# A layer of a hybrid decoder on one core: the sixteen best of 112 rank pairs, laid in 128 places, in place of all 256

## The chip, the core and the metric

The kernel runs on one core of a Trainium2 chip. TensorE (PE) multiplies matrices, VectorE (DVE) and ScalarE (ACT) work element by element, GpSimd (POOL) does so too and issues gathers by index, SyncE (SP) issues loads and stores. The engines run their own instruction streams and wait for one another by semaphores. The metric is the device time of one execution in microseconds (us).

## The reference

One layer for 1024 prompt tokens and 32 sample tokens: three mixers, then PEER, a layer of 16384 single-neuron experts with eight heads. What matters here is how PEER picks its experts. Each head has two score vectors of 128 per token; of each the sixteen best are taken, all 256 sums of one from each are formed, and the sixteen best sums name the experts.

```
v1, i1 = lax.top_k(s1, P_TOPK)
v2, i2 = lax.top_k(s2, P_TOPK)
cand = (v1[..., :, None] + v2[..., None, :]).reshape(P_BLOCK, P_HEADS, P_TOPK * P_TOPK)
cidx = (i1[..., :, None] * P_NKEYS + i2[..., None, :]).reshape(P_BLOCK, P_HEADS, P_TOPK * P_TOPK)
sc, sel = lax.top_k(cand, P_TOPK)
eidx = jnp.take_along_axis(cidx, sel, axis=-1)
gate = jax.nn.softmax(sc, axis=-1)
```

Both lists are sorted, so the sum of ranks i and j (from 0) has at least (i+1)(j+1)-1 others that are no smaller, and can be among the sixteen best only where (i+1)(j+1) is at most 16.

## The kernel before

The tokens are worked in two groups: a, three tiles of 128 tokens, and b, five tiles and one of 32 rows. Each goes through the mixers and then through `choose_experts` (called in `build`). After group a has chosen, its experts' rows are fetched and summed as "row jobs" spread over all later stages: GpSimd gathers one row per token (`gather_rows`, L2218) into a ring of six buffers, VectorE uses it (`row_job`: L2247 a product with its sum, L2249 a scaled add), and a gather into a buffer waits for the row job six before it.

In `choose_experts` each head has two halves, s = 0 and 1, and slot n = 2h+s. TensorE makes the queries (products of `w_q`) and the scores of slot n (L1775); ScalarE copies them to `sc` (L1835), two slots ahead at most. For group b TensorE also does 112 products with `u` between the slots; each of these and of the query products needs its weights split in two parts, which GpSimd does (L1793), in its queue between the gathers. Group a has no row jobs and no `u` products in this stage.

VectorE does `best16` on the scores of each half: over all tiles MAX8, then the indices, then the found values are replaced, MAX8 and indices again (L1902 to L1918, five instructions a tile). After half 1 it forms the sums in `cand` (L1932, 256 a tile), does `best16` on them, subtracts the maximum (L1945), splits the positions into the two ranks (L1946 to L1949), and turns the ranks into expert numbers by a comparison with 0 to 15, a product and a sum (L1954 to L1962, `picked`). In group b row jobs stand between these instructions, at fixed shares of the slot (`row_jobs_beside`). A `step` counts on a semaphore and `after(k)` waits until all but the last k steps are done.

Of the kernel before, what the change touches and what calls it, by code (L numbers as in the profile page):

```python
# [7 lines left out]
BF16 = mybir.dt.bfloat16  # L8
# [1660 lines left out]
def choose_experts(nc, m, d, sem, c, r):  # L1669
# [2 lines left out]
    NEGK = -3e38  # L1672
    RING = 3
    AHEAD = 2


    TURNS = 2 * HEADS
# [19 lines left out]
    with ExitStack() as ctx:  # L1697
# [11 lines left out]
        idf = sb("idf", [P, 2, nt, TOPK], BF16)  # L1709
        picked = sb("picked", [P, 2 * nt, TOPK, TOPK], BF16)  # L1710
        iota = sb("iota", [P, TOPK], BF16)
        cand = sb("cand", [P, nt, TOPK, TOPK])
        best = sb("best", [P, nt, TOPK])
        expo = sb("expo", [P, nt, TOPK])
        pos = sb("pos", [P, nt, TOPK], U32)
        half = sb("half", [P, 2, nt, TOPK], U32)
        halff = sb("halff", [P, 2, nt, TOPK], BF16)
        tot = sb("tot", [P, nt])
        w_loaded = [sem(f"c_w_loaded{i}") for i in range(2)]
        kept_stored = [sem(f"c_kept_stored{i}") for i in range(2)]  # L1720
# [5 lines left out]
        with nc.Block() as block:  # L1726
# [145 lines left out]
            @block.vector  # L1872
            def _(dve):
                n_seq = 0

                def step(ins):
                    nonlocal n_seq
                    ins.then_inc(seq, 1)
                    n_seq += 1

                def after(k):

                    dve.wait_ge(seq, n_seq - k)

                def row_jobs_beside(slot, part):

                    a, z = upto(slot - 1), upto(slot)
                    while r.done < a + int((z - a) * part + 1e-6):
                        row_job(dve, m, r)

                if tiles[-1][1] < P:
                    for x in (idx[:, :, nt - 1, :], best[:, nt - 1, :], pos[:, nt - 1, :]):
                        step(dve.memset(x, 0))
                step(dve.tensor_copy(iota[:], m.const[:, C_IOTA:C_IOTA + TOPK]))
                after(0)
                while r.done < upto(-1):
                    row_job(dve, m, r)

                def best16(values, out, where, beside):

                    for i, rows in tiles:
                        step(dve.max(out(i, rows, 0), values(i, rows)))  # L1902
                        beside((i + 1) / (5 * nt))
                    for i, rows in tiles:
                        after(nt - 1)
                        step(dve.max_index(where(i, rows, 0), out(i, rows, 0), values(i, rows)))
                        beside((nt + i + 1) / (5 * nt))
                    for i, rows in tiles:
                        after(nt - 1)
                        step(dve.match_replace(values(i, rows), out(i, rows, 0), values(i, rows), NEGK))  # L1910
                        beside((2 * nt + i + 1) / (5 * nt))
                    for i, rows in tiles:
                        after(nt - 1)
                        step(dve.max(out(i, rows, 1), values(i, rows)))
                        beside((3 * nt + i + 1) / (5 * nt))
                    for i, rows in tiles:
                        after(nt - 1)
                        step(dve.max_index(where(i, rows, 1), out(i, rows, 1), values(i, rows)))  # L1918
                        beside((4 * nt + i + 1) / (5 * nt))

                for h in range(HEADS):
                    for s in range(2):
                        n = 2 * h + s
                        dve.wait_ge(sc_kept, NG * (n + 1))
                        best16(lambda i, rows: sc[0:rows, n % AHEAD, i, :],
                               lambda i, rows, part: top[0:rows, s, i, 8 * part:8 * part + 8],
                               lambda i, rows, part: idx[0:rows, s, i, 8 * part:8 * part + 8],
                               lambda part: row_jobs_beside(n, part * (0.28 if s else 1)))
                        after(0)
                        dve.tensor_copy(idf[:, s], idx[:, s]).then_inc(sc_used, 1)  # L1930
                    for i, rows in tiles:
                        step(dve.tensor_tensor(cand[0:rows, i], top[0:rows, 0, i, :].unsqueeze(2).broadcast_to([rows, TOPK, TOPK]),  # L1932
                                               top[0:rows, 1, i, :].unsqueeze(1).broadcast_to([rows, TOPK, TOPK]), ALU.add))
                    row_jobs_beside(n, 0.35)
                    after(0)
                    if h >= 1:
                        dve.wait_ge(expd, h)
                        gate_sums(h - 1, dve, step, after)
                    best16(lambda i, rows: cand[0:rows, i].rearrange("p a b -> p (a b)"),
                           lambda i, rows, part: best[0:rows, i, 8 * part:8 * part + 8],  # L1940
                           lambda i, rows, part: pos[0:rows, i, 8 * part:8 * part + 8],
                           lambda part: row_jobs_beside(n, 0.35 + 0.4 * part))
                    after(0)

                    dve.tensor_tensor(expo[:], best[:], best[:, :, 0:1].broadcast_to([P, nt, TOPK]), ALU.subtract).then_inc(centred, 1)  # L1945
                    step(dve.tensor_scalar(half[:, 0], pos[:], 4, None, ALU.logical_shift_right))  # L1946
                    step(dve.tensor_scalar(half[:, 1], pos[:], 15, None, ALU.bitwise_and))
                    after(0)
                    step(dve.tensor_copy(halff[:], half[:]))  # L1949
                    row_jobs_beside(n, 0.8)  # L1950
                    after(0)

                    shape = [P, 2 * nt, TOPK, TOPK]
                    step(dve.tensor_tensor(picked[:], halff[:].rearrange("p s t k -> p (s t) k").unsqueeze(3).broadcast_to(shape),  # L1954
                                           iota[:].unsqueeze(1).unsqueeze(1).broadcast_to(shape), ALU.is_equal))
                    row_jobs_beside(n, 0.9)
                    after(0)
                    step(dve.tensor_tensor(picked[:], picked[:],
                                           idf[:].rearrange("p s t k -> p (s t) k").unsqueeze(2).broadcast_to(shape), ALU.mult))
                    after(0)  # L1960
                    for s, dst in enumerate((c.e1, c.e2)):
                        step(dve.tensor_reduce(dst[:, :, h * TOPK:h * TOPK + TOPK], picked[:, s * nt:s * nt + nt], AX, ALU.add))  # L1962
                    after(0)
                    row_jobs_beside(n, 1)
                dve.wait_ge(expd, HEADS)
                gate_sums(HEADS - 1, dve, step, after)
                if not m.tk.last:
                    dve.scalar_tensor_tensor(m.row_of[:, 0:nt], c.e2, float(NK), c.e1, ALU.mult, ALU.add)
# [724 lines left out]
```

## Time and profile before

| | us |
|---|---|
| three runs | 4064.91, 4068.05, 4077.58; median 4068.05 |
| profiled execution | 4061.72, span 4059.9 |
| VectorE busy | 3043.1 (75%) |
| TensorE busy | 3142.9 (77%) |
| GpSimd busy | 1961.8 (48%) |
| ScalarE busy | 1062.9 (26%) |

The shares are means over stages with different limits. Group a chooses between about 646 and 820 us, group b between 2079 and 2937 us; the rest of the span is not touched by the change.

### The profile page before, as it was taken

The page shows a single profiled execution, that of the slowest core. Times are in us where ns is not written, and L with a number is a line of the kernel's source. Part 1 is how long each engine was busy: PE and PEld are TensorE (multiplying, and loading weights), DVE is VectorE, ACT ScalarE, POOL GpSimd, SP SyncE. Part 2 cuts the span into 40 slices and gives each one's busy share as a digit, 9 for nine tenths or more (in the row PEclk, how much of TensorE's full clock was granted, in tenths as well). Part 3 has the DMA queues.
Part 4 walks back from the last instruction along what each step waited for, and adds up shares of the span by engine and source line. Part 5 has one row for each costly group of instructions (what it writes and reads, how often), then busy time and mean ns, then how long its engine had stood idle before and what let it go on. Part 6 is the DMA issues. An engine that isn't in the chain of part 4 may idle for free. (4 is left out here: it accounts for less than half of the span.)

```text
span 4059.9 us, 42454 instructions
## 1 busy us (share of the span) xinstructions
PE 3142.9 (77%) x15530; PEld 2633.8 (65%) x15530; DVE 3043.1 (75%) x5181; ACT 1062.9 (26%) x1527; POOL 1961.8 (48%) x1293
## 2 busy tenths in 40 slices
PE   5876976339848354997579999999489788898888
PEld 4855866329727243886567778777377677777666
DVE  2244326955557667987769999999999788898998
ACT  2243223012223212111222322323166322222221
POOL 0100003034444453775478787778412366666665
PEclk8976997769976656998889999999799899999999
DMA  3401422056655555998588888888555799999998
GB/s 107 116 10 53 116 75 74 11 192 235 224 214 188 178 185 175 364 358 307 189 275 280 271 268 270 269 265 280 197 211 214 285 390 388 391 391 390 388 388 328
DMA packets 348029, 965.30 MB, mean 238 GB/s; under 512 B 33562, under 2 KB 110410, under 8 KB 344486
## 3 DMA queue, kind: packets, MB, share of 16 engines
q0 software_dynamic: 158016, 573.26, 39.7%
q1 hardware_dynamic: 170894, 355.17, 25.9%
q10 hardware_dynamic: 18912, 34.17, 2.2%
q8 instruction: 123, 2.02, 0.2%
q14 instruction: 84, 0.69, 0.1%
HBM read 886.52 MB, written 76.41 MB: 237 GB/s over the span
## 5 line engine op out<-in xcount | busy, mean ns | idle before, releaser
L2218 POOL DMA_INDIRECT a_rows<-in_v,a_row_of x544 | 795.6, 1462 | 743.7 <-DVE a_row_tiles L2249 521.0
L2218 POOL DMA_INDIRECT a_rows<-in_u_rows,a_row_of x544 | 731.2, 1344 | 595.3 <-DVE a_row_hid L2247 385.0
L2247 DVE CUSTOM_DVE_ANT_0 a_rows<-a_rows,a_row_tiles 128x1024 f32<-128x1024 f32 x544 | 690.4, 1289 | 108.1 <-DMA a_rows<-in_u_rows,a_row_of 87.8
L2249 DVE SCALAR_TENSOR_TENSOR a_row_tiles<-a_rows,a_row_hid,a_row_tiles 128x1024 f32<-128x1024 f32 x416 | 694.6, 1670 | 69.4 <-DMA a_rows<-in_v,a_row_of 57.5
L91 PE MATMUL ps<-b_x_act_high,b_x_v_high 128*128 128x512 f32 x1024 | 419.2, 409 | 122.8 <-DVE x_act_low L2365 122.8
L91 PE MATMUL ps<-b_hd_high,b_wq_high 128*128 128x512 f32 (+1 forms) x1152 | 445.7, 387 | 57.3 <-POOL b_wq_low L1793 56.3
L92 PE MATMUL ps<-b_hd_low,b_wq_high 128*128 128x512 f32 (+1 forms) x1152 | 439.9, 382 | 0.0
L93 PE MATMUL ps<-b_hd_high,b_wq_low 128*128 128x512 f32 (+1 forms) x1152 | 439.6, 382 | 0.0
L92 PE MATMUL ps<-x_act_low,b_x_v_high 128*128 128x512 f32 x1024 | 413.1, 403 | 0.0
L93 PE MATMUL ps<-b_x_act_high,x_v_low 128*128 128x512 f32 x1024 | 412.5, 403 | 0.0
L1793 POOL TENSOR_TENSOR b_wq_low<-b_wq_raw,b_wq_high 128x1024 fp32r<-128x1024 f32 x128 | 323.6, 2529 | 15.5 <-ACT b_wq_high L1818 13.0
L91 PEld LDWEIGHTS ps<-b_x_act_high,b_x_v_high 128*128 128x128 f32 x1024 | 201.7, 197 | 182.0 <-issue 140.1
L91 PEld LDWEIGHTS ps<-b_hd_high,b_wq_high 128*128 128x128 f32 x1152 | 220.3, 191 | 117.9 <-POOL b_wq_low L1793 75.2
L2339 ACT CAST b_x_v_high<-b_x_v_raw 128x2048 fp32r<-128x2048 f32 x64 | 122.3, 1910 | 495.1 <-DMA b_x_v_raw<-in_v 495.1
L93 PEld LDWEIGHTS ps<-b_hd_high,b_wq_low 128*128 128x128 f32 x1152 | 220.1, 191 | 40.1
L92 PEld LDWEIGHTS ps<-b_hd_low,b_wq_high 128*128 128x128 f32 x1152 | 220.5, 191 | 38.2
L91 PE MATMUL ps<-b_x_high_again,b_w_spare 128*128 128x336 f32 x512 | 174.1, 340 | 83.2 <-DVE b_x_low L1565 46.9
L93 PEld LDWEIGHTS ps<-b_x_act_high,x_v_low 128*128 128x128 f32 x1024 | 201.1, 196 | 44.3
L92 PEld LDWEIGHTS ps<-x_act_low,b_x_v_high 128*128 128x128 f32 x1024 | 202.2, 197 | 41.8
L1818 ACT CAST b_wq_high<-b_wq_raw 128x1024 fp32r<-128x1024 f32 x128 | 134.5, 1051 | 345.5 <-DMA b_wq_raw<-in_u 286.1
L2249 DVE SCALAR_TENSOR_TENSOR b_y_more<-a_rows,a_row_hid,b_y_more 128x1024 f32<-128x1024 f32 x128 | 164.4, 1284 | 23.8 <-DMA a_rows<-in_v,a_row_of 21.2
L2362 DVE TENSOR_TENSOR x_v_low<-b_x_v_raw,b_x_v_high 128x2048 fp32r<-128x2048 f32 x64 | 146.2, 2285 | 28.5 <-ACT b_x_v_high L2339 28.4
(546 smaller groups left out, 6410.2 us busy)
## 6 DMA issues: line engine op xcount, KB each, us to landing
b_x_v_raw<-in_v SPq DMA_DIRECT2D x128, 512.0 KB, 14.0
b_wq_raw<-in_u SPq DMA_DIRECT2D x112, 512.0 KB, 4.8
gates<-b_gm_out SPq DMA_DIRECT2D x16, 2048.0 KB, 8.8
b_x_g<-gates SPq DMA_DIRECT2D x32, 1024.0 KB, 23.5
b_x_act_raw<-kept SPq DMA_DIRECT2D x128, 256.0 KB, 11.8
kept<-b_kept_act ACTq DMA_DIRECT2D x112, 256.0 KB, 5.2
a_wg_raw<-in_w_m SPq DMA_DIRECT2D x24, 512.0 KB, 3.6
b_wg_raw<-in_w_m SPq DMA_DIRECT2D x24, 512.0 KB, 6.7
```

The source lines that it names most:

```text
L91: pe.matmul(out, w[0], x[0], start=first, stop=False)
L92: pe.matmul(out, w[0], x[1], start=False, stop=False)
L93: return pe.matmul(out, w[1], x[0], start=False, stop=last)
L1793: pool.tensor_tensor(w[1][:, j % RING], raw[:, j % 2], w[0][:, j % RING].bitcast(F32), ALU.subtract).then_inc(w_low, 1)
L1818: act.copy(w[0][:, j % RING], raw[:, j % 2]).then_inc(w_high, 1)
L2218: pool.indirect_dma_start(m.rows[:, s % ROWS, :], None, src, bass.IndirectOffsetOnAxis(ap=m.row_of[:, t, k:k + 1], axis=0)).then_inc(r.loa ...
L2247: dve.tensor_tensor_reduce(row, row, sums, 1.0, 0.0, ALU.mult, ALU.add, hid[:, t, k:k + 1]).then_inc(r.used, 1)
L2249: dve.scalar_tensor_tensor(sums, row, hid[:, t, k:k + 1], sums, ALU.mult, ALU.add).then_inc(r.used, 1)
L2339: act.copy(v_high[:, p % RING], v_raw[:, p % RING]).then_inc(v_highs, 1)
L2362: dve.tensor_tensor(v_low[:, p % RING], v_raw[:, p % RING], v_high[:, p % RING].bitcast(F32), ALU.subtract).then_inc(v_lows, 1)
```

## The change

`cand` has 128 places a tile. Places 0 to 63 hold ranks 0 to 3 of the first list with all sixteen of the second, places 80 to 127 ranks 4 to 15 with 0 to 3 of the second; 64 to 79 are filled once with -3e38. From a position the ranks are now got in one of two ways, by whether it is 64 or more: both are worked out, and the difference is multiplied by the comparison and added.

```
+    FAR = 64
+    NEAR = FAR // TOPK
...
-        cand = sb("cand", [P, nt, TOPK, TOPK])
+        cand = sb("cand", [P, nt, 2 * FAR])
...
-        half = sb("half", [P, 2, nt, TOPK], U32)
-        halff = sb("halff", [P, 2, nt, TOPK], BF16)
+        half = sb("half", [P, 4, nt, TOPK], U32)
+        halff = sb("halff", [P, 4, nt, TOPK], BF16)
+        posf = sb("posf", [P, nt, TOPK], BF16)
...
+                step(dve.memset(cand[:, :, FAR:FAR + NEAR * NEAR], NEGK))
...
                     for i, rows in tiles:
-                        step(dve.tensor_tensor(cand[0:rows, i], top[0:rows, 0, i, :].unsqueeze(2).broadcast_to([rows, TOPK, TOPK]),
-                                               top[0:rows, 1, i, :].unsqueeze(1).broadcast_to([rows, TOPK, TOPK]), ALU.add))
+                        for at, firsts, seconds in ((0, slice(0, NEAR), slice(0, TOPK)),
+                                                    (FAR + NEAR * NEAR, slice(NEAR, TOPK), slice(0, NEAR))):
+                            u, v = firsts.stop - firsts.start, seconds.stop
+                            step(dve.tensor_tensor(cand[0:rows, i, at:at + u * v].rearrange("p (a b) -> p a b", b=v),
+                                                   top[0:rows, 0, i, firsts].unsqueeze(2).broadcast_to([rows, u, v]),
+                                                   top[0:rows, 1, i, seconds].unsqueeze(1).broadcast_to([rows, u, v]), ALU.add))
...
                     step(dve.tensor_scalar(half[:, 0], pos[:], 4, None, ALU.logical_shift_right))
                     step(dve.tensor_scalar(half[:, 1], pos[:], 15, None, ALU.bitwise_and))
+                    step(dve.tensor_scalar(half[:, 2], pos[:], 2, 15, ALU.logical_shift_right, ALU.bitwise_and))
+                    step(dve.tensor_scalar(half[:, 3], pos[:], NEAR - 1, None, ALU.bitwise_and))
+                    step(dve.tensor_copy(posf[:], pos[:]))
+                    after(1)
+                    step(dve.tensor_copy(halff[:], half[:]))
+                    after(1)
+                    step(dve.tensor_scalar(posf[:], posf[:], float(FAR), None, ALU.is_ge))
+                    after(1)
+                    step(dve.tensor_tensor(halff[:, 2:4], halff[:, 2:4], halff[:, 0:2], ALU.subtract))
                     after(0)
-                    step(dve.tensor_copy(halff[:], half[:]))
+                    step(dve.tensor_tensor(halff[:, 2:4], halff[:, 2:4],
+                                           posf[:].unsqueeze(1).broadcast_to([P, 2, nt, TOPK]), ALU.mult))
+                    after(0)
+                    step(dve.tensor_tensor(halff[:, 0:2], halff[:, 0:2], halff[:, 2:4], ALU.add))
                     row_jobs_beside(n, 0.8)
```

The comparison of L1954 then reads `halff[:, 0:2]`, and `best16` reads `cand[0:rows, i]`. On VectorE in group b, before, this stands between the scores' last indices and the first row job of a head (`b_` is the group, `a_rows` the ring of gathered rows, an ISA row is L2247's product and its sum):

```order
L1930 CAST b_idf<-b_idx 128x96
L1932 TENSOR_TENSOR b_cand<-b_top 128x256 x5
L1932 TENSOR_TENSOR b_cand<-b_top 32x256
L2247 ISA a_rows,a_row_hid<-a_rows,a_row_tiles 128x1024
L2247 ISA a_row_hid 128x1
```

And so it stands there now (lines are higher by the added ones; three more pairs of 64 and 48 stand ahead):

```order
L1939 TENSOR_TENSOR b_cand<-b_top 128x64
L1939 TENSOR_TENSOR b_cand<-b_top 128x48
L1939 TENSOR_TENSOR b_cand<-b_top 128x64
L1939 TENSOR_TENSOR b_cand<-b_top 128x48
L1939 TENSOR_TENSOR b_cand<-b_top 32x64
L1939 TENSOR_TENSOR b_cand<-b_top 32x48
L2267 ISA a_rows,a_row_hid<-a_rows,a_row_tiles 128x1024
L2267 ISA a_row_hid 128x1
```

Six adds have become twelve, and the row jobs keep their places. Behind the search, between the last indices and the comparison, VectorE had this before:

```order
L1918 MAX_INDEX b_pos<-b_best,b_cand 32x8
L1945 TENSOR_TENSOR b_expo<-b_best 128x96
L1946 TENSOR_SCALAR b_half<-b_pos 128x96
L1947 TENSOR_SCALAR b_half<-b_pos 128x96
L1949 CAST b_halff<-b_half 128x192
L2249 SCALAR_TENSOR_TENSOR a_row_tiles<-a_rows,a_row_hid,a_row_tiles 128x1024
L1954 TENSOR_TENSOR b_picked<-b_halff,b_iota 128x3072
```

And now it has this:

```order
L1953 TENSOR_TENSOR b_expo<-b_best 128x96
L1954 TENSOR_SCALAR b_half<-b_pos 128x96
L1955 TENSOR_SCALAR b_half<-b_pos 128x96
L1956 TENSOR_SCALAR b_half<-b_pos 128x96
L1957 TENSOR_SCALAR b_half<-b_pos 128x96
L1958 CAST b_posf<-b_pos 128x96
L1960 CAST b_halff<-b_half 128x384
L1962 TENSOR_SCALAR b_posf<-b_posf 128x96
L1964 TENSOR_TENSOR b_halff<-b_halff 128x192
L1966 TENSOR_TENSOR b_halff<-b_halff,b_posf 128x192
L1969 TENSOR_TENSOR b_halff<-b_halff 128x192
L2269 SCALAR_TENSOR_TENSOR a_row_tiles<-a_rows,a_row_hid,a_row_tiles 128x1024
```

Seven instructions have come in, each before the same row job, and nothing has moved on the other engines.

## Rows read from the trace of the kernel before

**Rows 1.** The page's head.
```profile
span 4059.9 us, 42454 instructions
```
**Rows 2.** Three stretches: busy us of PE, PEld, DVE, ACT, POOL; clock, DMA.
```profile
665.00:805.00 140.00, 68.55 (x310) 66.52 (x308) 137.38 (x575) 18.70 (x37) 20.74 (x8) 0.75 0.08 26
2100.00:2850.00 750.00, 717.18 (x3277) 586.99 (x3276) 735.62 (x1410) 218.96 (x294) 610.99 (x337) 0.98 0.83 273
2890.00:2937.00 47.00, 0.00 (x0) 0.00 (x0) 46.20 (x124) 0.28 (x1) 8.03 (x9) 0.50 0.39 127
```
**Rows 3.** Waits (total us, times, longest): the first row 640:830, the others 2040:2890.
```profile
ACT a_sc L1835 <- DVE a_idf L1930: 67.6, 12, 9.4
...
POOL a_rows L2218 <- DVE a_row_tiles L2249: 76.8, 47, 2.5
...
DVE b_top L1902 <- ACT b_sc L1835: 2.3, 4, 1.1
```
**Rows 4.** VectorE's timeline in group a's last head: start, us, instruction.
```profile
802.45 0.67 DVE L1902 MAX8 a_top<-a_sc 128x8 f32<-128x128 f32 x3
...
806.08 0.19 DVE L1930 CAST a_idf<-a_idx 128x48 bf16<-128x48 uint32 x1
...
807.99 1.08 DVE L1902 MAX8 a_best<-a_cand 128x8 f32<-128x256 f32 x3
...
813.62 0.21 DVE L1945 TENSOR_TENSOR a_expo<-a_best 128x48 f32<-128x48 f32 x1
813.75 0.18 DVE L1946 TENSOR_SCALAR a_half<-a_pos 128x48 uint32<-128x48 uint32 x1
...
814.06 0.21 DVE L1949 CAST a_halff<-a_half 128x96 bf16<-128x96 uint32 x1
814.30 1.76 DVE L1954 TENSOR_TENSOR a_picked<-a_halff,a_iota 128x1536 bf16<-128x1536 bf16 x1
```
**Rows 5.** Groups by line and form: busy us, mean ns of one, idle before.
```profile
L1932 DVE TENSOR_TENSOR a_cand<-a_top 128x256 f32<-128x256 f32 x24 | 8.7, 415 | 0.0
...
L1738 DVE TENSOR_TENSOR b_gate<-b_expo,b_tot 128x96 f32<-128x96 f32 x8 | 2.1, 258 | 0.3
...
L1738 DVE TENSOR_TENSOR a_row_gate<-a_expo,a_tot 128x48 f32<-128x48 f32 x8 | 1.7, 208 | 0.3
```
**Rows 6.** Timeline where the stages of choosing end, group a's and group b's.
```profile
822.21 1.75 SPq L166 DMA_DIRECT2D a_x<-in_x  x4
...
2937.13 1.08 PE L2021 MATMUL ps<-a_const,b_e 128*128 128x128 f32 x4 [52.98 <-PEq L1726]
```
**Rows 7.** Timelines of VectorE and of GpSimd in one head of group b.
```profile
2381.81 3.09 DVE L2249 SCALAR_TENSOR_TENSOR a_row_tiles<-a_rows,a_row_hid,a_row_tiles 128x1024 f32<-128x1024 f32 x1
...
2387.06 1.19 DVE L2247 CUSTOM_DVE_ANT_0 a_rows<-a_rows,a_row_tiles 128x1024 f32<-128x1024 f32 x1
...
2389.10 2.94 DVE L1945 TENSOR_TENSOR b_expo<-b_best 128x96 f32<-128x96 f32 x1
...
2381.40 2.41 POOL L1793 TENSOR_TENSOR b_wq_low<-b_wq_raw,b_wq_high 128x1024 fp32r<-128x1024 f32 x1
...
2388.53 0.94 POOL L2218 DMA_INDIRECT a_rows<-in_u_rows,a_row_of  x1 [2.41 <-DVE a_row_hid L2247]
2389.49 2.42 POOL L1793 TENSOR_TENSOR b_wq_low<-b_wq_raw,b_wq_high 128x1024 fp32r<-128x1024 f32 x1
```
**Rows 8.** Two lines of group b: ns min/median/max, first and last start.
```profile
L1930 DVE CAST b_idf<-b_idx x16: 191/206/541, 2129.8 to 2899.3; 128x96 bf16<-128x96 uint32 x16
...
L1945 DVE TENSOR_TENSOR b_expo<-b_best x8: 258/2922/2935, 2171.4 to 2921.7; 128x96 f32<-128x96 f32 x8
```
**Rows 9.** TensorE's timeline: the score products of three slots.
```profile
2337.69 1.61 PE L1775 MATMUL ps<-b_keys,b_q 128*128 128x128 f32 x12
...
2385.72 1.61 PE L1775 MATMUL ps<-b_keys,b_q 128*128 128x128 f32 x12
...
2446.98 1.61 PE L1775 MATMUL ps<-b_keys,b_q 128*128 128x128 f32 x12
```

More of the change, by code:

```diff
@@ L1938, in _ @@
                         gate_sums(h - 1, dve, step, after)
-                    best16(lambda i, rows: cand[0:rows, i].rearrange("p a b -> p (a b)"),
+                    best16(lambda i, rows: cand[0:rows, i],
                            lambda i, rows, part: best[0:rows, i, 8 * part:8 * part + 8],
@@ L1953, in _ @@
                     shape = [P, 2 * nt, TOPK, TOPK]
-                    step(dve.tensor_tensor(picked[:], halff[:].rearrange("p s t k -> p (s t) k").unsqueeze(3).broadcast_to(shape),
+                    step(dve.tensor_tensor(picked[:], halff[:, 0:2].rearrange("p s t k -> p (s t) k").unsqueeze(3).broadcast_to(shape),
                                            iota[:].unsqueeze(1).unsqueeze(1).broadcast_to(shape), ALU.is_equal))
```

## The prediction

> **What bounds the kernel now.** The program takes 4059.9 us in its profiled execution [rows 1], but the change touches only the two stages in which the experts are chosen, so those are read by themselves. In 665 to 805 us (first stage, three tiles) VectorE is busy for 137.4 of 140 us, TensorE for 69, GpSimd for 21 [rows 2]: VectorE alone sets the pace. The waits say the same: ScalarE stands 67.6 us until VectorE has freed a score buffer [rows 3]. The stage ends with VectorE; the loads of the next stage begin at 822.2 us [rows 6], 8 us behind the last head's comparison at 814.30 [rows 4], which VectorE fills with that head's last instructions, so every microsecond off VectorE here is off the end.
>
> The second stage (six tiles) is not so clean. In 2100 to 2850 us VectorE is busy for 735.6 of 750, TensorE for 717, GpSimd for 611 [rows 2]. Whom do they wait for? GpSimd waits 76.8 us for VectorE's row jobs, while VectorE waits only 2.3 us for scores, in four places [rows 3]. TensorE looks full, but it isn't the bound: its score products, one block per half head, start at 2337.69, 2385.72 and 2446.98 [rows 9], so one half head takes 48.0 us and the next 61.3. The same jobs fit into 48, so TensorE has some 13 us of slack per head of 109. VectorE sets the pace, and behind it GpSimd's queue, in which TensorE's weight splits (L1793) stand behind row gathers (L2218) that wait for VectorE. In the last 47 us, 2890 to 2937, TensorE does nothing, VectorE works for 46.2 [rows 2], and TensorE's next block begins at 2937.13, after 53 us without work [rows 6]: there VectorE is alone again.
>
> One thing makes VectorE's busy time longer than its work. Its two-input instructions stop while GpSimd runs a split. In the head at 2381 us a split runs from 2381.40 for 2.41 us; the row job of 2381.81 takes 3.09 us and ends 1.09 after the split; the next split, at 2389.49, makes the subtraction of L1945 (96 elements) take 2.94 us [rows 7]. Over the eight heads that subtraction has a minimum of 258 ns and a median of 2922 [rows 8].
>
> **The change, priced.** *Sixteen best of 128 instead of 256.* The same fifteen instructions on three tiles take 806.08-802.45 = 3.63 us over 128 scores and 813.62-807.99 = 5.63 over 256 pairs [rows 4]. That is 2.00 us a head, or 0.133 us per instruction; six tiles have 30, so 4.0 us a head.
>
> *Two adds instead of one.* Three adds take 8.7/8 = 1.09 us a head with 415 ns each [rows 5], so one starts (1.09-0.415)/2 = 0.338 us after the other, 0.077 less than its duration. Adds of 48 and 96 elements take 208 and 258 ns [rows 5], 1.04 ns per element, so 64 elements should take 225. The two new adds then step by 0.148+0.131 = 0.279 in place of 0.338: 0.06 us a tile, with the last one's tail 0.18 a head in the first stage and 0.36 in the second. From below, the short one can't cost less than nothing (0.13 a tile more than I take); from above, if both cost 0.338 like the long one, 72 of them cost 24 us. They are nearest to the 48-element row; I take that. The Trainium skill ("VectorE: DVE Perf Modes", the section on the TRN2 errata) says that each SBUF-source instruction pays a fixed cost, so that many small ones pay it many times, which speaks against this edit. By its estimate of 58 cycles plus the elements at 0.96 GHz the pair costs 0.24 against 0.33 us, and the sum below would be about 2 us better.
>
> *The longer way from position to halves.* Now it is two scalar operations and a cast, 814.30-813.75 = 0.55 us until the comparison starts: a step of 0.10, durations of 0.18 and 0.21, and two hand-overs of 0.03 [rows 4]. After, there are four scalar operations (0.40), a cast of the positions beside them (0.13), the cast of 192 values (0.26, between the 0.21 for 96 in [rows 4] and 0.31 if it grew like an add), and three adds of 96 values that wait for one another, 0.258+0.03 each: 1.66. The comparison with 64 lies beside the second cast. The extra is 1.1 us a head. In the second stage, with twice the elements (steps of 0.12, a cast of 0.36, adds of 0.36), it is 2.17 against 0.64: 1.5 us a head. The dtype is one that no add of this size has in these rows; if those adds cost 208 ns, the extra falls by 0.15 (first stage) and 0.45, and if none of the seven overlapped it would rise to about 2. The fill of the gap in the candidates is one instruction per stage, some 0.2 us like the 48-element add: lost in the rounding, covered or not.
>
> *First stage*: 2.00+0.18-1.1 = 1.05 us a head, 8.4 us for eight, all on the path.
>
> *Second stage, last head*: no split is left, VectorE is alone: 4.0+0.36-1.5 = 2.8 us.
>
> *Second stage, the other seven heads*: the gross is the same 2.8 a head, 31 us in all. But the saved instructions lie between row jobs, and there a split decides. After the row job that ends at 2388.25 a gather starts at 2388.53 and the split follows at 2389.49 [rows 7]. A row job that VectorE wants to start in the split's 2.4 us ends 1.09 after the split however early VectorE came. Shortening six instructions from 2.25 to 1.45 us (a fifteenth of 5.63 and of 3.63 each) is then lost. A split comes after about every second row job in this part: between the splits of 2381.40 and 2389.49 there are two [rows 7]. So I count half of the 4.0. The longer chain is hidden in part: the subtraction and the four scalar operations can come ahead of the split that now stops the subtraction, and casts and adds come behind it; from the split's end that is about 1.0 us more, without cover 1.5, and I take 1.2. That leaves 2.0+0.36-1.2 = 1.15 a head, 8 for seven. Whatever VectorE gains passes on: GpSimd's waits for row jobs shrink, and TensorE has the 13 us.
>
> Sum: 8.4+2.8+8 = 19 us. The profiled execution took 4061.7 us (span 4059.9), the runs 4064.9 to 4077.6, with a median of 4068.05. Taken from the profiled one it gives 4042.5, from the median 4049; I predict from 4066, between the median and the lowest run: 4047.
>
> **Rivals.** *Nothing is absorbed* (the stage is bound by VectorE's own work): 8.4+22.6 = 31 us, 4035. For it: VectorE is 98% busy and hardly waits; a shorter gap can even let a row job slip in ahead of a split, which gains over 2 us at once. Against: the stops are inside that busy time.
>
> *The seven heads give nothing* (the splits absorb it all, or GpSimd's queue is the bound): then 11 us are left, and 3 to 5 if the longer chain is paid and the shorter search isn't: 4055 to 4063. For it: VectorE's four waits for scores [rows 3] show that scores come only just in time at some half heads. Against: GpSimd's 76.8 us of waiting for VectorE.
>
> *Slower: new stops in the chain.* Casts and two-input adds are what a split stops (a cast of L1930 takes up to 541 ns, 206 in the median [rows 8]), and the change adds five such to each head. The Trainium skill ("SBUF — State Buffer", "Who interferes with whom") says that VectorE's second port is GpSimd's, an exclusive lock, held against casts and scalar operations in their two-port modes and against two SBUF inputs; the trace agrees for the adds and the cast above, and shows no scalar operation stopped. A stop costs 2.92-0.26 = 2.67 us. Seven of them more than now, one a head, eat the 19 us; from 1.7 a head the kernel is slower by 0.3%; two a head give 4085. Against: behind the split at 2389.49 GpSimd's next work is a gather that waits for the row job behind the chain, so a second split can't come while GpSimd is at that limit.
>
> **How the numbers follow.** A measurement of this kernel can tell about 0.3%, 12 us, from no change. Chances: forecast 0.53 (its own range is a third to two thirds of the search absorbed, and 0.15 us more or less in the chain: 4040 to 4054), nothing absorbed 0.22, seven heads give nothing 0.19, slower 0.06. Faster by over 0.3%: all of the second and nine tenths of the first, 0.70; slower 0.05; the rest, 0.25, same. The range of 8 in 10 takes in the second and most of the third: 4030 to 4062.
>
> **What would show it.** Three-tile heads should take 20.4 us instead of 21.5, and the first stage end 8 us earlier; MAX8 over pairs should cost what it costs over scores. In the second stage heads should shorten by 1 to 1.5 us, the row jobs' mean durations rise a little (more stops), and the last head shorten by 2.8. I am wrong if the small adds cost more than 0.2 us a step, if the chain takes over 2.5 us without a split, or if splits fall into it twice a head.

## The result, and the profile after

The changed kernel takes 4022.42 us (median of four runs, 4020.41 to 4031.96) against 4071.95 for the kernel before, run beside it: a ratio of 0.9884, 95% interval 0.986 to 0.9908. It is 1.2% faster, by some 47 us where 19 were forecast, and lies below the range. Page head of the changed kernel's profiled execution (4020.41 us):

```profile
span 4018.6 us, 42640 instructions
```

Where the time came from is read from two stretches in each trace: group a's stage, from its first MAX8 over scores to the end of its row index (L1988), and group b's, from its first MAX8 over scores to TensorE's transposes (L2041, L2021 before). Group a's went from 173.8 to 164.3 us (9.5 less; 8.4 forecast), group b's from 858.5 to 830.2 (28.3 less; 10.8 forecast).

In group a each term came within 0.15 us a head of its forecast. VectorE's timeline of the changed kernel in the last head (compare [rows 4]): start, us, instruction.

```profile
802.21 0.19 DVE L1934 CAST a_idf<-a_idx 128x48 bf16<-128x48 uint32 x1
802.31 0.84 DVE L1939 TENSOR_TENSOR a_cand<-a_top 128x64 f32<-128x64 f32 x6
...
803.88 0.68 DVE L1906 MAX8 a_best<-a_cand 128x8 f32<-128x128 f32 x3
...
807.52 0.21 DVE L1953 TENSOR_TENSOR a_expo<-a_best 128x48 f32<-128x48 f32 x1
807.65 0.18 DVE L1954 TENSOR_SCALAR a_half<-a_pos 128x48 uint32<-128x48 uint32 x1
...
808.14 0.26 DVE L1960 CAST a_halff<-a_half 128x192 bf16<-128x192 uint32 x1
808.32 0.17 DVE L1962 TENSOR_SCALAR a_posf<-a_posf 128x48 bf16<-128x48 bf16 x1
808.44 0.21 DVE L1964 TENSOR_TENSOR a_halff<-a_halff 128x96 bf16<-128x96 bf16 x1
...
809.17 1.76 DVE L1974 TENSOR_TENSOR a_picked<-a_halff,a_iota 128x1536 bf16<-128x1536 bf16 x1
```

The search takes 807.52-803.88 = 3.64 us where it took 5.63; from the cast to the first MAX8 it is 1.67 us where it was 1.91; from the first scalar operation to the comparison 1.52 where it was 0.55. That is 1.99+0.24-0.97 = 1.26 us a head.

The same stretches as in [rows 2] (the last two moved with the program), then the waits of [rows 3]:

```profile
665.00:805.00 140.00, 68.73 (x336) 66.75 (x334) 136.90 (x662) 21.40 (x41) 25.59 (x9) 0.77 0.09 29
2090.00:2840.00 750.00, 727.42 (x3366) 595.09 (x3365) 734.96 (x1538) 223.88 (x301) 649.11 (x349) 1.00 0.85 282
2850.00:2898.00 48.00, 0.00 (x0) 0.00 (x0) 46.38 (x149) 0.92 (x3) 10.51 (x11) 0.53 0.47 158
```
```profile
ACT a_sc L1838 <- DVE a_idf L1934: 71.8, 12, 10.4
...
POOL a_rows L2238 <- DVE a_row_tiles L2269: 46.3, 29, 3.2
...
DVE b_top L1906 <- ACT b_sc L1838: 2.5, 3, 1.3
```

VectorE is as full as before in each stretch and hardly waits for scores (2.5 us), so it still sets the pace, and GpSimd's waits for row jobs shrank from 76.8 to 46.3 us, as forecast. But TensorE too is busy for 727 of 750 us in the second stretch, where it was for 717. How the stages end (compare [rows 6]): start, us, instruction, idle before.

```profile
817.08 4.17 SPq L166 DMA_DIRECT2D a_x<-in_x  x8
...
2898.28 1.94 PE L2041 MATMUL ps<-a_const,b_e 128*128 128x128 f32 x8 [49.82 <-PEq L1729]
```

The surprise is in group b's first seven heads. Below, a stop is the time by which an instruction of VectorE takes longer because GpSimd runs a split beside it. Cutting each head of both traces at the same instructions gives means over those seven heads:

| part of a head | before | after | forecast |
|---|---|---|---|
| adds and gate sums, to the first MAX8 over pairs | 6.35 | 5.51 | -0.36 |
| search of the pairs with its six row jobs ("the best part") | 23.14 | 19.14 | -2.0 |
| from L1953 to the comparison (the chain) | 4.59 | 6.11 | +1.2 |
| everything else | 75.53 | 75.25 | 0 |
| head | 109.61 | 106.01 | -1.15 |

The last head, where no split runs, went from 87.37 to 84.21 us: 3.2 less, with 4.0 from the search, 0.5 from the adds and -1.2 from the chain. In the other seven the part with the search also shrank by 4.0, on average; single heads lie on levels: 19.1 us in three of them, 21.2 in two, 15.9 and 18.4 in one each.

### The profile page after: what moved, and what is told of

It reads as the page before. It is cut to its first block and busy times, and to the rows that moved or that the text cites. A ratio compares the mean times of both kernels' runs of the same rounds, so it can differ in the third digit from the quotient of the medians.

```text
span 4018.6 us, 42640 instructions
## 1 busy us (share of the span) xinstructions
PE 3128.5 (78%) x15530; PEld 2623.3 (65%) x15530; DVE 3008.9 (75%) x5367; ACT 1061.9 (26%) x1527; POOL 1955.8 (49%) x1293
## 5 line engine op out<-in xcount | busy, mean ns | idle before, releaser
L2238 POOL DMA_INDIRECT a_rows<-in_v,a_row_of x544 | 773.3, 1421 | 732.7 <-DVE a_row_tiles L2269 505.8
L2267 DVE CUSTOM_DVE_ANT_0 a_rows<-a_rows,a_row_tiles 128x1024 f32<-128x1024 f32 x544 | 700.8, 1309 | 114.4 <-DMA a_rows<-in_u_rows,a_row_of 94.2
L91 PE MATMUL ps<-b_x_high_again,b_w_spare 128*128 128x336 f32 x512 | 173.7, 339 | 78.4 <-DVE b_x_low L1565 46.7
L93 PE MATMUL ps<-b_x_high_again,b_w_spare 128*128 128x336 f32 x512 | 163.2, 319 | 0.0
## 6 DMA issues: line engine op xcount, KB each, us to landing
b_x_g<-gates SPq DMA_DIRECT2D x32, 1024.0 KB, 23.3
```

The costliest lines, as they stand in the source:

```text
L91: pe.matmul(out, w[0], x[0], start=first, stop=False)
L93: return pe.matmul(out, w[1], x[0], start=False, stop=last)
L2238: pool.indirect_dma_start(m.rows[:, s % ROWS, :], None, src, bass.IndirectOffsetOnAxis(ap=m.row_of[:, t, k:k + 1], axis=0)).then_inc(r.loa ...
L2267: dve.tensor_tensor_reduce(row, row, sums, 1.0, 0.0, ALU.mult, ALU.add, hid[:, t, k:k + 1]).then_inc(r.used, 1)
```

## The experiments

Several theories stand against each other in the expectations: A, the stops behind GpSimd's splits add up to the same whatever VectorE does, so savings come through whole; B, half of the saving is absorbed, as in the prediction, and the difference is scatter; C, part of it lies outside the two stages; and later S and P, in which the order of splits, gathers and row jobs decides. The table has what was measured; "best part" and "chain" are means over group b's first seven heads.

| kernel | median us | ratio to before (95%) | stage a | stage b | best part | chain |
|---|---|---|---|---|---|---|
| before (first profile) | | | 173.8 | 858.5 | 23.1 | 4.6 |
| 1 before again | 4070.1 | 1.0004 (0.9993 to 1.0015) | 173.7 | 859.0 | 23.3 | 4.6 |
| changed (first profile) | 4022.42 | 0.9884 (0.986 to 0.9908) | 164.3 | 830.2 | 19.1 | 6.1 |
| 2 group a alone | 4057.81 | 0.9971 (0.9961 to 0.9981) | 164.2 | 861.7 | 23.6 | 4.6 |
| 3 group b alone | 4035.86 | 0.9926 (0.9908 to 0.9944) | 173.8 | 825.7 | 19.0 | 5.9 |
| 4 no chain | 4003.83 | 0.9838 (0.9822 to 0.9854) | 156.5 | 819.6 | 19.6 | 2.7 |
| 5 search over 192 | 4064.25 | 0.9988 (0.9977 to 1.0) | 174.0 | 856.0 | 22.6 | 5.9 |
| 6 search over 64 | 4017.47 | 0.9866 (0.9841 to 0.989) | 156.1 | 825.0 | 18.6 | 6.3 |
| 7 eights | 4027.0 | 0.9892 (0.9871 to 0.9912) | 160.6 | 831.3 | 19.7 | 5.0 |
| 8 chain alone | 4090.39 | 1.0051 (1.0036 to 1.0065) | 183.7 | 870.7 | 23.6 | 5.8 |
| 9 changed again | 4021.08 | 0.9901 (0.9875 to 0.9928) | 164.3 | 826.3 | 18.4 | 6.3 |
| 10 gathers shifted | 4037.03 | 0.9944 (0.9924 to 0.9964) | 163.8 | 841.3 | 17.8 | 7.1 |
| 11 changed, pairs | 4020.39 | 0.9894 (0.9871 to 0.9916) | 164.2 | 824.4 | 16.8 | 7.3 |
| 12 before, pairs | 4045.31 | 0.9944 (0.9926 to 0.9962) | 173.9 | 835.4 | 20.0 | 4.7 |

**1. The kernel before again.** No edit.

> The kernel before, unchanged: a second profile of it, to learn what two profiles of one kernel differ by. Theory A (the saving of the last stage came through whole, because the stops behind GpSimd's splits cost the same sum whatever VectorE does between them): the stage from group b's first MAX8 to TensorE's transposes at its end takes 858 us again, within 2 us, and its stops sum to about 254 us. Theory B (half of the saving is absorbed, and the profile of the kernel before happened to lie in a long phase of the splits): the stage lies 5 to 15 us below 858.5 or scatters by so much. Theory C (some of the difference lies outside the two search stages and is only scatter): the stretch between the stages and that behind them differ from the first profile by some 3 to 6 us.

Both stages came out within 0.6 us, though this profiled execution was 17.3 us longer than the first: those 17 us lie in stretches that the change does not touch. So differences of the stages count, and some 5 to 15 us elsewhere are scatter. B's "long phase" of the first profile is out.

**2 and 3. One group alone.** The new layout, search and chain in one of the two stages (`few` is the last group, or the other one):

```
+    few = not m.tk.last
-        cand = sb("cand", [P, nt, 2 * FAR])
+        cand = sb("cand", [P, nt, 2 * FAR if few else TOPK * TOPK])
...
+                    if few:
...
+                    else:
+                        for i, rows in tiles:
+                            step(dve.tensor_tensor(cand[0:rows, i].rearrange("p (a b) -> p a b", b=TOPK), top[0:rows, 0, i, :].unsqueeze(2).broadcast_to([rows, TOPK, TOPK]),
...
```

> The change in group a's stage alone; group b's searches are as before. Both theories: group a's stage 9 to 10 us shorter. A and B: the stage of group b as before (858 us), so about 10 us below the kernel before. Theory C: if the stretch between the stages is really shortened by the change in group a, 5 us more, so 15 us below.

> The change in group b's stage alone; group a's searches are as before. Theory A: the stage of group b 28 us shorter (830 us), the time 28 to 31 us below the kernel before. Theory B: 11 to 14 us below.

Group a's stage gives 9.6 us, group b's 32.8 to 33.4, and the medians fall by 11.6 and 33.6. The two sum to 45, about as much as the whole change. C isn't borne out, though not excluded: 11.6 is nearer to 10 than to its 15, and the stretch between the stages scatters between 1253 and 1267 us over all the traces. A holds so far; the forecast of 11 us for group b is refuted.

**4. Without the chain.** The seven added instructions left out, so that halves are decoded as before:

```
-                    step(dve.tensor_scalar(half[:, 2], pos[:], 2, 15, ALU.logical_shift_right, ALU.bitwise_and))
-                    step(dve.tensor_scalar(half[:, 3], pos[:], NEAR - 1, None, ALU.bitwise_and))
-                    step(dve.tensor_copy(posf[:], pos[:]))
...
-                    step(dve.tensor_tensor(halff[:, 0:2], halff[:, 0:2], halff[:, 2:4], ALU.add))
+                    step(dve.tensor_copy(halff[:, 0:2], half[:, 0:2]))
```

> The changed kernel without the seven instructions that decode the two layouts; places from 64 up are then read as ranks of the first layout, so other rows of the table are gathered for them. Theory A: what VectorE is spared comes through whole: about 1.1 us a head in group a (9 us) and 1.3 us a head in group b (10 us), so 19 us below the changed kernel, and the sum of the stops in group b stays near 255 us less what the chain's two one-input casts and its comparison draw on themselves. Theory B: 9 us in group a and 5 in group b, 14 us below. If the stops that the chain draws on itself (21.7 us against 19.0 before) are stops added by it, 22 us below.

18.6 us below the changed kernel: 7.7 in group a, 6.7 to 10.6 in group b (against its two profiles). The time is A's number (19 us, where B said 14); the two stages alone, 14.4 to 18.3 us, would not decide between them. Leaving the chain out frees the stop too, but not for nothing: in five of seven heads the split that stopped the chain stops the comparison (L1974 in the changed kernel), and the part from there on is 14.2 to 14.4 us where it was 12.0 to 12.2.

**5 and 6. Other widths.** The same decode, but another width for the search. First 192:

```
-        cand = sb("cand", [P, nt, 2 * FAR])
+        cand = sb("cand", [P, nt, 192])
+                step(dve.memset(cand[:, :, 2 * FAR:192], NEGK))
```

and 64:

```
-                    best16(lambda i, rows: cand[0:rows, i],
+                    best16(lambda i, rows: cand[0:rows, i, 0:64],
```

> The changed kernel with 64 places of filler behind its 128, so that the search of the pairs runs over 192. Group a's stage: 8 x 15 steps x 0.067 us = 8 us longer than with 128 in each theory. Group b's stage was 830 us with 128 places. Theory A (what VectorE is spared or burdened with comes through whole): 8 x 30 x 0.067 = 16 us more, 846 us, and the best part of a head 21.1 us where it was 19.1; the time 4046 us. Theory B (half is absorbed in the stops): 8 us more, 838 us, the time 4038 us. Theory S (which engine gets the port is settled by how much search work stands between two row jobs: five steps are 1.3 us with 128 places, less than GpSimd takes to issue a gather and come to its next split, about 1.4 us, so that the row job is in the port first; with 192 places they are 1.6 us and the split is first again): the heads fall back into the pattern gather, split, stopped row job, the best part is 22.4 us in most heads, half way between the 23.6 of before and the 21.2 of the two heads of the changed kernel that stayed in it; the stage 851 us, the time 4051 us.

> The changed kernel searching only the first 64 of its 128 places; the pairs in the others are laid out and left out of the search. Group a's stage 8 us shorter in each theory. Theory A: group b's stage 16 us shorter than with 128 places, 814 us, unless TensorE, which needs 754 us of the stretch up to the last scores (778 us long), becomes the bound and holds back some 2 to 5 us; the time 3998 us. Theory B: 8 us shorter, 822 us, the time 4006 us. Theory S: 1.0 us of search between two row jobs, so that the row job is first in every head; the two heads that stayed in the other pattern leave it: 20 us shorter, 810 us, the time 3994 us.

These two break A. With the chain in all four (number 8 has it with 256 places), group b's stage is 870.7, 856.0, 830.2 or 826.3, and 825.0 us for 256, 192, 128 and 64 places. Each step takes the same 16 us of search off VectorE, and the stage gives 15, 26 to 30, and 1 to 5. (Some 5 of the 15 come from the adds, which number 8 has as the kernel before does: 6.4 us to the first MAX8 over pairs against 5.7.) Group a, which has no row jobs, gives 9.7, 9.7 and 8.2. With 192 places the best part is 22.4 to 23.1 us in six heads, as S forecast; with 64 it is 19.1 or 19.2 in four of seven, and S said that it would fall by 2. So S's order of events is right at 192 and its "row job first" wrong at 64. The rows say why. In the kernel with 192 places, GpSimd's, then VectorE's timeline of one head:

```profile
2275.57 0.94 POOL L2239 DMA_INDIRECT a_rows<-in_u_rows,a_row_of  x1 [1.84 <-DVE a_row_hid L2268]
2276.53 2.40 POOL L1796 TENSOR_TENSOR b_wq_low<-b_wq_raw,b_wq_high 128x1024 fp32r<-128x1024 f32 x1
2280.30 0.95 POOL L2239 DMA_INDIRECT a_rows<-in_v,a_row_of  x1 [1.36 <-DVE a_row_tiles L2270]
...
2274.08 1.22 DVE L2268 CUSTOM_DVE_ANT_0 a_rows<-a_rows,a_row_tiles 128x1024 f32<-128x1024 f32 x1
2276.60 3.43 DVE L2270 SCALAR_TENSOR_TENSOR a_row_tiles<-a_rows,a_row_hid,a_row_tiles 128x1024 f32<-128x1024 f32 x1
```

This is the order of the kernel before [rows 7]: a gather waits for a row job, the split comes right behind it, and the row job that VectorE reaches then is stopped (3.43 us for 1.25). Two heads of the changed kernel have it as well (best parts of 21.2 and 21.3). Here is the first of them, GpSimd and VectorE:

```profile
2360.79 0.94 POOL L2238 DMA_INDIRECT a_rows<-in_u_rows,a_row_of  x1 [1.51 <-DVE a_row_hid L2267]
2361.74 2.42 POOL L1796 TENSOR_TENSOR b_wq_low<-b_wq_raw,b_wq_high 128x1024 fp32r<-128x1024 f32 x1
...
2361.48 3.78 DVE L2269 SCALAR_TENSOR_TENSOR a_row_tiles<-a_rows,a_row_hid,a_row_tiles 128x1024 f32<-128x1024 f32 x1
```

But in the heads on 19.1 the order is another. The same two engines of the changed kernel, one head later:

```profile
2457.29 2.40 POOL L1796 TENSOR_TENSOR b_wq_low<-b_wq_raw,b_wq_high 128x1024 fp32r<-128x1024 f32 x1
2459.85 1.76 POOL L2238 DMA_INDIRECT a_rows<-in_v,a_row_of  x1 [0.16 <-issue]
2461.92 0.94 POOL L2238 DMA_INDIRECT a_rows<-in_u_rows,a_row_of  x1 [0.30 <-issue]
2462.88 2.94 POOL L1796 TENSOR_TENSOR b_wq_low<-b_wq_raw,b_wq_high 128x1024 fp32r<-128x1024 f32 x1
...
2457.35 3.44 DVE L2267 CUSTOM_DVE_ANT_0 a_rows<-a_rows,a_row_tiles 128x1024 f32<-128x1024 f32 x1
...
2462.30 1.25 DVE L2269 SCALAR_TENSOR_TENSOR a_row_tiles<-a_rows,a_row_hid,a_row_tiles 128x1024 f32<-128x1024 f32 x1
...
2464.79 2.11 DVE L2267 CUSTOM_DVE_ANT_0 a_rows<-a_rows,a_row_tiles 128x1024 f32<-128x1024 f32 x1
```

GpSimd now lags: its gathers wait for nothing ("issue"). Behind the stopped row job, which ends at 2460.79, six steps of search take 1.5 us, and the next row job is at work at 2462.30, 0.58 us ahead of the split. This time the split waits: it takes 2.94 us in place of 2.41, so that most of it lies behind the row job's end (2463.55), beside five steps of search, and the row job behind them is stopped for only 0.9 us. With three splits in each best part, the stops on its six row jobs sum to 5.5 to 5.7 us with 256 places (in four of the seven heads of either profile; 2.6 to 4.6 in the others), 6.3 to 6.7 in five heads with 192, 7.2 with 128 in the old order, and 4.9 in the new one. With 64 places, GpSimd and VectorE:

```profile
2257.01 1.59 POOL L2238 DMA_INDIRECT a_rows<-in_u_rows,a_row_of  x1 [0.30 <-issue]
2258.62 2.42 POOL L1796 TENSOR_TENSOR b_wq_low<-b_wq_raw,b_wq_high 128x1024 fp32r<-128x1024 f32 x1
...
2256.52 1.25 DVE L2269 SCALAR_TENSOR_TENSOR a_row_tiles<-a_rows,a_row_hid,a_row_tiles 128x1024 f32<-128x1024 f32 x1
...
2258.75 3.38 DVE L2267 CUSTOM_DVE_ANT_0 a_rows<-a_rows,a_row_tiles 128x1024 f32<-128x1024 f32 x1
```

The steps are so short that the free row job comes beside the gather, not the split; the gather ends 0.82 us behind it, the split follows, and the next row job arrives 0.13 us after the split and is stopped in full. The stops sum to 7.0 us in those four heads, 2.1 more than with 128: what the search saved.

A second limit stands close behind, which the theories price at most in passing (A, for 64 places). TensorE works from one half head's scores to the next [rows 9]. Two half heads of the kernel before, then two of the changed kernel (columns as in [rows 2]):

```profile
2337.69:2385.72 48.03, 48.03 (x229) 40.23 (x228) 47.64 (x121) 17.00 (x23) 39.40 (x24) 1.00 0.87 295
2385.72:2446.98 61.26, 56.66 (x254) 45.34 (x253) 61.12 (x92) 14.93 (x21) 50.34 (x27) 0.97 0.79 253
```
```profile
2427.52:2475.55 48.03, 48.03 (x229) 40.23 (x228) 45.49 (x147) 16.74 (x22) 44.28 (x25) 1.00 0.90 303
2475.55:2532.24 56.69, 54.89 (x253) 44.28 (x252) 56.55 (x79) 15.35 (x21) 48.77 (x26) 1.00 0.82 272
```

The first half takes 48.03 us both times (48.0 to 49.0 in these seven heads of every run), and TensorE has no gap in it. The second leaves TensorE idle for 1.8 us where it was 4.6. So such a head of the changed kernel can shrink by some 2 us (an estimate, with TensorE's products as they are), however short the search gets. In number 4 two heads leave TensorE idle for 0.2 and 0.5 us in the second half, in number 11 two for 0.7 and 0.8: these are about as short as its work. With 64 places 1.7 to 3.2 us are left. There the rows show that stops took back what the search saved; how much TensorE's work would have held back without them, no run tests.

**7. A cheaper decode.** Sixteen firsts by eight seconds, and eight more places for the first alone (136 in all), so that three scalar operations, a cast and one add decode a place:

```
+    NEAR = 8
+    FAR = TOPK * NEAR
...
+                    step(dve.tensor_scalar(half[:, 0], pos[:], 3, 15, ALU.logical_shift_right, ALU.bitwise_and))
+                    step(dve.tensor_scalar(half[:, 1], pos[:], 7, None, ALU.bitwise_and))
+                    step(dve.tensor_scalar(half[:, 2], pos[:], 4, 8, ALU.logical_shift_right, ALU.bitwise_and))
...
+                    step(dve.tensor_copy(halff[:, 0], half[:, 0]))
+                    step(dve.tensor_tensor(halff[:, 1], half[:, 1], half[:, 2], ALU.add))
```

> Another layout of pairs that can be among the best: the first eight seconds for each of the sixteen firsts, then the last eight seconds for the first alone, 136 places in the reference's order, so that a place is decoded by shifts and masks and one add of 48 or 96 columns, without the comparison, the difference, the product and the second cast. Theory A: the decode costs some 0.8 us a head less than in the changed kernel and the eight more places 0.13 us (group a) and 0.25 us (group b) more: 5 us and 4.5 us, the time 4013 us; bounds are the changed kernel, 4022 us, and the one without the decode, 4004 us. Theory B: half in group b: 4015 us.

Group a's stage is 3.6 us shorter. In group b the chain is 1.1 us a head shorter, but the adds 0.8 longer, and three heads of seven went back to 21.3 us in the best part: nothing is left, and the time is that of the changed kernel within its interval. A and B both missed.

**8. The chain alone.** The seven instructions added to the kernel before.

> The kernel before with the seven instructions of the decode added; what they make is not used. Theory A: what they cost when they were left out of the changed kernel: 7.7 us in group a and 10.6 us in group b, 18 us above the kernel before, 4088 us. Theory B: 7.7 us and 5 us, 4082 us. If new stops come with them (the one-input comparison took a stop of up to 2.7 us in the changed kernel): up to 7 x 2.7 = 19 us more, 4107 us.

20 us slower: 9.9 in group a, 11.7 to 12.2 in group b. The time is within 3 us of A's number, and no stops were added in the chain, since each of the seven heads still has one there (5.8 us against 4.6, and 3.1 against 1.9 in the last head, which has none).

**9 and 10. The changed kernel again, and its gathers shifted by one** against the splits:

```
-   gather_rows(pool, m, d, r, a + (z - a) * (i + 1) // len(turn))
+   gather_rows(pool, m, d, r, a + max(0, (z - a) * (i + 1) // len(turn) - 1))
```

> The changed kernel, unchanged: a second profile. Theory P (the search's saving comes through in a head whose splits have changed their place against the row jobs, and is absorbed by some 1.7 of 4.0 us in a head where they have not): each head's best part lies on one of two levels, 19.1 or 21.2 us, with three splits in it each time; which heads lie on which may differ from the first profile. Theory A (the stops' sum is conserved): the best parts scatter about 19.7 us without levels.

> The changed kernel with GpSimd's gathers one behind against its splits in group b's stage, so that a split stands between the other two gathers; nothing else moves. Theory P: the heads go to one level together: all on 19.1 us in the best part, 4 us off the stage (826 us, the time 4018 us), or all on 21.2 us, 11 us more (841 us, 4033 us). Theory A: the stage stays at 830 us within 2 us, the time at 4022 us.

The second profile has the levels again: 19.0 or 19.1 in three heads, 15.9 in two, 18.1 and 21.7 in one each. Two levels were too few: in the heads with 15.9 us one stop fell into the chain (7.5 us for 5.9). The shift gave a stage of 841.3 us (4037 us in all), the stage named for "all on 21.2 us", but for other reasons: three heads have only two splits in the best part (17.3 us) but a chain of 8.5, all seven have a longer part from the comparison on (14.1 to 14.4 us for 12.0 to 12.2), and the first head takes 114.0 us, 8.5 more. That the order moves the sum is borne out; which order comes of an edit was not foreseen.

**11 and 12. Row jobs in pairs.** No work added or taken, only the six row jobs of the best part made two at a time:

```
-    while r.done < a + int((z - a) * part + 1e-6):
+    while r.done < a + int((z - a) * part / pair + 1e-6) * pair:
...
-                           lambda part: row_jobs_beside(n, 0.35 + 0.4 * part))
+                           lambda part: row_jobs_beside(n, 0.35 + 0.4 * part, 2))
```

> The changed kernel with the six row jobs of each best part made in three pairs (behind search steps 6, 17 and 28) in place of one by one (every five steps); the same work. Theory P: 11 steps of search, 2.9 us, now stand behind two row jobs, and a split of 2.41 us that comes behind the two gathers lies mostly beside search: the stops of the best part fall from 4.9 to 7.2 us to some 1 to 4 us, the part to 15.5 to 18 us, the stage by 10 to 25 us; TensorE's 754 us of work in the 778 us up to the last scores hold it to about 20 us. The time 4000 to 4012 us. Theory A: the stops turn up elsewhere in the head, the stage stays at 830 us, 4022 us.

> The kernel before with the row jobs of the best part in pairs, as in the changed kernel with pairs. Theory P: 11 steps of 0.39 us, 4.3 us, stand behind two row jobs, more than a split's 2.41 us and both gathers' issue need: the best part falls from 23.6 to 18.3 to 20 us, the stage by 25 to 37 us, less what returns as stops elsewhere; the time 4033 to 4050 us. Theory A: no change, 4070 us.

In the kernel before, P's time came: 21 us less, 23 to 24 off group b's stage (25 to 37 forecast), with the search still over 256 pairs. Its GpSimd and VectorE in one head:

```profile
2378.70 2.40 POOL L1793 TENSOR_TENSOR b_wq_low<-b_wq_raw,b_wq_high 128x1024 fp32r<-128x1024 f32 x1
2382.46 1.69 POOL L2218 DMA_INDIRECT a_rows<-in_v,a_row_of  x1 [1.36 <-DVE a_row_tiles L2249]
...
2380.88 1.31 DVE L2249 SCALAR_TENSOR_TENSOR a_row_tiles<-a_rows,a_row_hid,a_row_tiles 128x1024 f32<-128x1024 f32 x1
2382.11 1.21 DVE L2247 CUSTOM_DVE_ANT_0 a_rows<-a_rows,a_row_tiles 128x1024 f32<-128x1024 f32 x1
```

The split runs beside the steps between two pairs, and the row jobs come as it ends: the stops of the best part, 2.6 to 5.7 us in the kernel before, fall to 1.4 to 2.2 us, and the other parts of a head stay as they were. In the changed kernel four heads fall to 14.6 to 15.2 us, but the split comes in the chain instead (7.6 to 8.6 us for 5.9), and three stay at 19.2 to 19.7. The stage is 2 to 6 us shorter than in its two profiles without pairs, the time the same (4020.39 against 4021.08): P's 10 to 25 us missed.

## Why the prediction was wrong

The direction, the bound and the first stage were right; what failed is one step of the second stage: "So I count half of the 4.0." The part with the search shrank by the whole 4.0 us a head on average, because in most heads splits and row jobs met in another order.

- *First stage.* 1.05 us a head forecast, 9.5/8 = 1.19 measured. The search was right to 0.01 us; the adds gained 0.24 for 0.18; the chain cost 0.97 for 1.1.
- *Last head.* 2.8 forecast, 3.2 measured, the difference being adds (0.5 for 0.36) and chain (1.2 for 1.5).
- *Small slips.* 2.00+0.18-1.1 is 1.08, not 1.05, which is 0.2 us in all; and of the chain's casts and two-input adds four are new in a head, not five.
- *Half absorbed.* The mechanism exists, but a share isn't what describes it. From 256 to 192 places the best part gives 1.0 of 2.0 us, from 192 to 128 it gives 3.4 to 4.2 of 2.0, from 128 to 64 between -0.2 and 0.6. A stop's length is set by what stands beside the split, and when the row jobs come earlier by some tenths, splits and row jobs change places. In the heads that kept the old order the search gave 23.6-21.2 = 2.4 of 4.0, near the half; most heads did not keep it. I had priced the old order alone, read from one head, although the first rival named the other ("a shorter gap can even let a row job slip in ahead of a split").
- *The adds and the gate sums*: 0.84 a head for 0.36, in the last head 0.5; the rest are shorter stops at the adds and the gate. *The chain*: 1.5 for 1.2, and 1.2 in number 8.
- *Nothing is absorbed*, the rival that said 31 us: nearest, 38 to 42 in the two stages of the two profiles.
- *New stops in the chain*: not borne out in the main. In six of seven heads the one stop of the chain moved from L1945 (L1953 now) to an instruction behind it. The first head has a second one (7.5 us for 5.9), as have two heads of number 9; in these the best part took 15.9 us, so a stop had changed its place.
- *TensorE's slack*: misread. The half head of 61.3 us is not the same work as that of 48.0: it has 254 products against 229, and TensorE is busy in it for 56.7 us, at a granted clock of 0.97. The changed kernel needs 54.9 us for it at 1.00, so there were some 6 us a head to gain (an estimate from the rows in numbers 5 and 6), not 13. The forecast did not suffer, since 3.6 us a head were gained, but the next bound is nearer than it says.
- *The base.* 4066 was too low by 6 us against the 4071.95 of the runs beside, and with 38 to 42 us off the stages the remaining 5 to 9 of 47 are within the ratio's interval (37 to 57 us) and within what number 1 shows as scatter elsewhere.

What was not settled: which of the orders a head falls into. Two profiles of the same changed kernel differ in it; that it follows from where GpSimd stands when the head begins is a guess, which no run tests.

## What to carry to other kernels

Where two engines hold one another up, a saving on one of them has no fixed price: the sum depends on the order in which they meet, in steps, and a row of the trace gives the price for its own order only. Vary the size (here 256, 192, 128, 64 places) before believing a slope, look how much work the next engine has of its own (here TensorE, 1.8 us from full), and try moving the colliding work first: putting six row jobs in pairs gave 21 us with nothing else changed, nearly half of what the whole change gave.

## What the runs showed of the hardware

- In group b's stage a gather that GpSimd issues beside a running row job ends 0.81 to 0.83 us after that row job (all 151 such gathers before, 165 of 166 after) and takes 1.75 us in the median; one with no row job beside it takes 0.94 to 0.95. So a row job holds up gathers as a split stops row jobs.
- Who comes first is not read off the starts alone. In group b's stage, over the eight traces of numbers 1, 5, 6, 9, 11, 12 and the two first ones, a row job recorded 0.7 to 0.9 us ahead of a split kept it waiting in all 34 cases (the split took over 2.6 us); one recorded 0.3 to 0.5 us ahead was itself stopped in 185 of 218 (it took over 1.6 us).
- A one-input scalar operation can be stopped. Two lines of the changed kernel's group b: ns min/median/max.

```profile
L1953 DVE TENSOR_TENSOR b_expo<-b_best x8: 259/260/1803, 2154.1 to 2881.6; 128x96 f32<-128x96 f32 x8
...
L1962 DVE TENSOR_SCALAR b_posf<-b_posf x8: 180/1570/2964, 2156.7 to 2882.7; 128x96 bf16<-128x96 bf16 x8
```

  The prediction had found none in the kernel before. The Trainium skill ("SBUF — State Buffer", "Who interferes with whom") counts scalar operations in their two-port modes among those that the lock stops, and this trace agrees: 2964 ns where 180 is the least, in a head where it starts at 2475.11 us and a split runs from 2475.63 to 2478.01.
- TensorE's granted clock rose in group b's stage without an edit to TensorE, from 0.98 to 1.00, the upper level (2.4 GHz) throughout. The stretch from the first MAX8 to the last scores, in number 1 and in the changed kernel (busy us as in [rows 2], then the clock):

```profile
2091.00:2898.00 807.00, 769.96 (x3513) 627.57 (x3511) 786.89 (x1500) 232.76 (x315) 659.02 (x366) 0.98 0.82 273
```
```profile
2068.00:2846.00 778.00, 754.89 (x3487) 617.27 (x3487) 757.84 (x1586) 231.42 (x310) 674.28 (x364) 1.00 0.85 282
```

  Its busy time for nearly the same matmuls fell by 15 us, and its waits for splits in these stretches from 35.9 to 23.1 us. That leaves TensorE 97% busy there, so little more can be had from VectorE alone in these heads (argued from the busy time, not tested).
